# Expert weights in transfers of 2 MB into pairs of ring slots

## The diff under test

In the loop, SyncE issues one transfer for two neighbouring units, 2 MB, into two neighbouring slots, once the second of the two is counted as used. Each partition gets two pieces of 8 KB, which lie 1 MB apart in memory. The transfer raises the semaphore of the pair's first slot alone; TensorE waits on it for either unit of the pair, and keeps a wait on the unit's own semaphore for the first expert, whose twelve single transfers are as they were.

```diff
+    def moe_pair(j):
+
+        s = (N_PRE + j) % SLOTS
+        return ring[:, s:s + 2, :] if j < SLOTS else more_ring[:, j - SLOTS:j - SLOTS + 2, :]
+
...
         def stream(i, expert):
-            for j in range(MOE_UNITS):
-                sp.wait_ge(S["unit_used"], moe_used(i - 1, j))
-                src = moe_w[bass.ds(expert, 1), j].rearrange("e p n -> (e p) n")
-                nc.sync.dma_start(moe_place(j), src).then_inc(moe_sem(j), 16)
+            for j in range(0, MOE_UNITS, 2):
+                sp.wait_ge(S["unit_used"], moe_used(i - 1, j + 1))
+                src = moe_w[bass.ds(expert, 1), j:j + 2].rearrange("e j p n -> (e p) j n")
+                nc.sync.dma_start(moe_pair(j), src).then_inc(moe_sem(j), 16)
...
         def unit_here_moe(i, n):
-            pe.wait_ge(moe_sem(n), moe_full(i, n))
+            pe.wait_ge(moe_sem(n), moe_full(FIRST, n))
+            pe.wait_ge(moe_sem(n - n % 2), moe_full(i, n - n % 2))
```

## What the kernel has to compute

```python
def clamped_swiglu(gu):
    glu = jnp.minimum(gu[..., :D_FF], SWIGLU_LIMIT)
    lin = jnp.clip(gu[..., D_FF:], -SWIGLU_LIMIT, SWIGLU_LIMIT)
    return glu * jax.nn.sigmoid(SWIGLU_ALPHA * glu) * (lin + 1)

def moe_ffn(h, w_router, b_router, w_gate_up, b_gate_up, w_down, b_down):
    logits = (h @ w_router + b_router).astype(jnp.float32)
    top_val, top_idx = lax.top_k(logits, TOP_K)
    gate = jax.nn.softmax(top_val, axis=-1)
    ...
    def expert_block(args):
        tok, e = args
        gu = h[tok] @ w_gate_up[e] + b_gate_up[e]        # 1024 x 2048
        return clamped_swiglu(gu) @ w_down[e] + b_down[e]  # 1024 x 1024
    ...
```

## The kernel as it stood

| what | value |
|---|---|
| time, median of 3 | 1286.9 us (1286.53 to 1288.95) |
| profiled execution, its own time | 1288.51 us |
| profiled execution, span | 1286.6 us |
| TensorE busy | 1178.8 us (92%) |
| VectorE busy | 509.7 us (40%) |
| ScalarE busy | 189.1 us (15%) |
| read from memory | 456.11 MB, 357 GB/s over the span |
| chain that ended last | TensorE 59%, DMA 23%, VectorE 7%, SyncE's queue 3% |
| transfers `ring<-in_moe_w` | 192 of 1 MB, median 22.9 us from issue to landing |

### Its profile

How to read it: one execution, slowest core, us unless ns; L and a number is a source line. 1 busy time by engine, 2 the same in 40 slices (tenths; PEclk the granted TensorE clock), 3 DMA queues, 4 the chain that set the end, 5 groups by cost and what they waited for, 6 DMA issues and landing times.

```text
span 1286.6 us, 34313 instructions
## 1 busy us (share of the span) xinstructions
PE 1178.8 (92%) x14725; PEld 637.2 (50%) x14725; DVE 509.7 (40%) x1164; ACT 189.1 (15%) x505; POOL 72.7 (6%) x120
## 2 busy tenths in 40 slices
PE   4799899997999999999999999999999997899994
PEld 1696666686444454444444444444444442344441
DVE  0113255545454434343434344334344433333346
ACT  2123444404200000000000100000000000000002
POOL 2006022160000000000000000000000000000000
PEclk9899799999999999999999999999999998999998
DMA  9935287372899999999999999999999999999993
GB/s 321 343 103 194 80 287 268 138 268 82 300 399 421 421 421 419 419 422 422 423 421 420 419 420 423 422 422 421 419 420 422 422 422 421 420 421 422 422 422 140
DMA packets 77790, 459.59 MB, mean 357 GB/s; under 512 B 9124, under 2 KB 10804, under 8 KB 27712
## 3 DMA queue, kind: packets, MB, share of 16 engines
q1 hardware_dynamic: 69552, 437.98, 83.6%
q0 software_dynamic: 5072, 13.60, 3.1%
q10 hardware_dynamic: 3088, 6.84, 1.6%
HBM read 456.11 MB, written 3.19 MB: 357 GB/s over the span
## 4 chain that ended last, share of the span: by engine, by line
PE 59%; DMA 23%; DVE 7%; SPq 3%; issue 2%; ACT 2%; DVEq 0%; ACTq 0%
PE ps L1910 23%; DMA more_ring<-in_moe_w 23%; PE ps L1925 7%; PE ps L1892 5%; PE ps L1600 5%; PE ps L1957 3%; PE ps L1813 3%; SPq L541 3%; PE ps L1562 2%; PE ps L1769 1%; PE ps L1545 1%; PE ps L1697 1%; DVE gate_of L1366 1%; PE ps L1640 1%; DVE sig L1382 1%
## 5 line engine op out<-in xcount | busy, mean ns | idle before, releaser
L1910 PE MATMUL ps<-ring,xT 128*32 128x256 f32 x6240 | 371.0, 382 | 6.0 <-DMA ring<-in_moe_w 5.3
L1910 PEld LDWEIGHTS ps<-ring,xT 128*32 128x32 f32 x6240 | 188.0, 110 | 155.9 <-issue 37.4
L1925 PE MATMUL ps<-more_ring,aT 128*32 128x512 f32 x1920 | 221.3, 593 | 14.1 <-DMA more_ring<-in_moe_w 14.1
L1423 DVE TENSOR_TENSOR acc<-acc,ps 128x1024 f32<-128x1024 f32 x93 | 113.6, 1221 | 133.4 <-PE ps L1957 133.4
L1910 PE MATMUL ps<-more_ring,xT 128*32 128x256 f32 x2080 | 121.3, 380 | 12.3 <-DMA more_ring<-in_moe_w 12.3
L1925 PEld LDWEIGHTS ps<-more_ring,aT 128*32 128x32 f32 x1920 | 60.9, 110 | 139.4 <-issue 112.2
L1892 PE MATMUL ps<-hq,token_of 128*32 128x256 f32 x1608 | 93.7, 380 | 11.9 <-DVE gate_of L1366 11.6
L919 ACT ACTIVATE sig<-glu 128x256 f32<-128x256 f32 x70 | 28.5, 408 | 496.1 <-DVE glu L1379 496.1
L1379 DVE TENSOR_SCALAR glu<-ps 128x256 f32<-128x256 f32 x70 | 28.7, 410 | 181.3 <-PE ps L1910 181.3
L1910 PEld LDWEIGHTS ps<-more_ring,xT 128*32 128x32 f32 x2080 | 64.9, 110 | 63.9 <-DMA more_ring<-in_moe_w 22.5
L1892 PEld LDWEIGHTS ps<-hq,token_of 128*32 128x32 f32 x1608 | 50.7, 110 | 66.9 <-DVE gate_of L1366 27.5
(11 more groups left out here) (323 smaller groups left out, 981.4 us busy)
## 6 DMA issues: line engine op xcount, KB each, us to landing
ring<-in_moe_w SPq DMA_DIRECT2D x192, 1024.0 KB, 22.9
more_ring<-in_moe_w SPq DMA_DIRECT2D x192, 1024.0 KB, 24.2
ring<-in_ada_w SPq DMA_DIRECT2D x24, 1024.0 KB, 6.8
ring<-in_in_w SPq DMA_DIRECT2D x6, 960.0 KB, 13.6
latT<-in_cache_lat_t POOLq DMA_DIRECT2D x8, 512.0 KB, 3.7
lat<-in_cache_lat POOLq DMA_DIRECT2D x8, 512.0 KB, 3.9
ring<-in_out_w SPq DMA_DIRECT2D x4, 1024.0 KB, 6.0
x<-in_x_in ACTq DMA_DIRECT2D x3, 512.0 KB, 13.7
```

The lines of the kernel that those rows point to most:

```text
L1423: nc.vector.tensor_tensor(acc[:, t, :], acc[:, t, :], z_pair(t), ALU.add).then_inc(S["z_added"], 1)
L1910: ins = nc.tensor.matmul(out.rearrange("p (a n) -> p a n", a=8), xT[:, g, 2 * j + k, :], w[:, k, :, q, :], start=False, stop=(j == 3 and k ...
L1925: ins = nc.tensor.matmul(out[q * SUB:(q + 1) * SUB, :], a_of(kt0 + k, g), w[:, k, c, :], start=(n == 8 and k == 0), stop=(n == 11 and k == 1))
```

## Measured

Change in run time: +0.29%.

With the pairs the kernel takes 1291.31 us, the median of 8 runs (1290.66 to 1292.9), against 1288.66 us (1286.49 to 1292.03) for the kernel before in the same eight rounds. The ratio is 1.0029, with a 95% interval of 1.002 to 1.0038, so it is slower, by 2.6 to 4.9 us. (The ratio and its interval are estimated from all the runs; it is not the quotient of the two medians, which is 1.0021.) The profiled execution of the kernel after took 1292.9 us with a span of 1291.1 us.

A forecast was written before the change was run, and what follows sets the result against it. The prediction took the kernel as bound by the weight stream from about 365 to 1267 us. It summed 1286.9 - 8.4 + 1.9 + 1.5 = 1282 us and went to 1283 us, range 1273 to 1291.

The forecast's parts named there:

- the price of a completion packet: DMA engines in the loop: 186 fewer marks each, at 45 ns (30 to 60), shorten the weight stream by 8.4 us.
- the way to slower: Weight stream: marks overlap with data, rate stays 421 GB/s, only end and start remain, 1291 us; chance of slower 0.25.
- The end: Behind the last landing: both last units land together, so two units of TensorE's work follow in place of one, +1.9 us.
- The start: Start of the stream, short of free slots: a transfer waits for a second released slot, +0 to 2.5 us, 1.5 summed.
- The middle: Elsewhere in the stream: transfers are 24.2 us in flight, nearly ten units deep; one slot held longer doesn't drain the queue.

## Looking back

### Why the prediction was wrong

It was 1283 us, a gain; the kernel became slower, 1291.31 us against 1288.66 us (ratio 1.0029, 1.002 to 1.0038). The sum started from 1286.9 us, the median of three runs of the kernel before; beside the change it took 1288.66 us, so 1.8 us of the distance are no effect of the change.

**The main cause.** A pair makes both sides of the ring wait for its second unit, while the stream's rate stays as it was: the landings of the loop's first and last expert lie 903.4 us apart before and after. At the end TensorE has the products of two units left behind the last landing in place of one: from the last landing to the end the kernel took 19.3 us before and 21.1 us after. With the last expert alone put back to single transfers it was 19.3 us again. The rest, a last landing 0.9 us later between the two traces (counted from the first expert product), was there when the loop's first expert had landed and never grew. The kernel with 1 MB transfers and only the waits of the change was as slow as the change (1.0029, 1.0018 to 1.004). Within these intervals that is the whole of the effect, shown without one larger transfer.

**The step that failed: the price of a completion packet.** I took the 16 packets under 512 B of each transfer for marks with a price of 30 to 60 ns, no row having one, and got 8.4 us from 186 fewer of them on each engine. The price was nothing that shows. In the packet records of the kernel before, which were there to be read, a packet of 4 bytes takes 9.4 ns and one of 8 KB 314 ns, so even counted in full 186 would have given 1.7 us (an estimate). And not even that showed: with 2307 small packets in place of 4613 between 480 and 1200 us the queue moved 301.94 MB in place of 302.39. With pairs from the fifth expert of the loop to the last but one, the landings from place 6 to the end lay 751.4 us apart, with single transfers 751.3, 751.5 and 751.9 us in three kernels. The Trainium skill, "DMA: Bandwidth & Descriptors", says in its section on the anatomy of one DMA, which describes transfers from GpSimd, that on trn2 the bubble of the semaphore write is tiny, about one cycle. By that rule the term is next to nothing, and these runs, with transfers from SyncE, agree.

**What warned of it.** The DMA share stood at 1.01 beside 421 GB/s, so the times of packets add up to more than the stretch and overlap. The prediction named this as the way to slower, with 1291 us, and gave it too little weight. That 1291 us is so near the 1291.31 us measured is in part luck: 1286.9 + 1.9 + 2.5 us gives it, with the kernel before 1.8 us too fast and the start at its upper bound of 2.5 us where the trace shows 0.9, and the two errors cancel. Eight packets of 314 ns are 2.51 us for 1 MB on one engine, more than the 2.49 us that 1 MB took; so on the mean the trace left no gap between transfers that a larger one could close.

**The end, right.** +1.9 us was forecast, +1.8 us came. With single transfers, but all four units of the last expert's down weights waited for together, the end grew by 7.5 us and the kernel by 0.6% (1.0045 to 1.0075). There is no slack at the end that takes up such a delay.

**The start, about right, its size not settled.** Up to 2.5 us were forecast, 1.5 in the sum. The trace shows 0.9 us. In three kernels without pairs in the first four experts of the loop, the last landing came 944.7, 944.7 and 945.9 us after the first expert product, in four with coarser waits there 946.7 to 947.0 us: 0.8 to 2.3 us apart. But with the loop's first expert put back alone, the time was still 0.01 to 0.2% over the kernel before, and its own last unit landed 43.2 us after the first expert product (42.5 before), although it was issued at the same distance as before. With the first four put back, and the last, the cost was gone (0.9995, 0.9986 to 1.0004). In the 50 us behind the first expert product the three kernels had moved 16.38 to 16.77 MB, the four 15.85 to 16.15 MB, and from the loop's first expert on the landings kept their distance. So it belongs to the first few experts, where the stream runs at 334 GB/s for want of slots. Which waits make it, and how much of it is scatter (1.2 us between executions whose code is the same up to there, more than the 0.9 us), stays open.

**The middle, right.** A transfer was in flight for over 20 us, and a slot that comes free one unit later didn't matter. After the wide block at place 19 the DMA engines did fall to 351 GB/s for 5 us in the trace after, and the next expert still landed 31.0 us later, 31.2 before.

### What to carry to other kernels

Here the queue was about ten transfers deep and the DMA share at one, and going from 1 to 2 MB was no lever. Before such a change, hold the time of the data packets against the time of the bytes: where they fill it, as here, there is no gap to win. What the larger transfer did change is the grain of the waits on both sides of the ring, and its price was read at the two ends of the stream, one unit of work behind the last landing above all. If the larger grain is wanted for another reason, give the first few and the last item the fine one: pairs for 26 of 31 experts cost nothing measurable.

### What the runs showed of the hardware

A transfer over 64 partitions isn't half of one over 128. With each unit in two transfers of 64 partitions, the packets still of 8 KB and all issued by one engine in turn, a packet took 488 ns in place of 314 and the stream ran at 271 GB/s between 600 and 1200 us in place of 421; the kernel took 1724.35 us (at best 1655.1) in place of 1287.36. The rate was not steady: between 1400 and 1600 us it was 321 GB/s. The Trainium skill, "SBUF — State Buffer", says in its section on issuing two DMAs to hit both halves that the ports are picked by the partition span of a single transfer, that two transfers can't be fused, and that only one over all 128 partitions reaches all ports. The slower packets and the lower rate agree with it; which engines met at which port no run here shows.

During a wait of 8.06 us at the end TensorE's clock went to the lower of its two levels: the granted clock was 0.50 of 2.4 GHz from 1259.9 to 1270 us, over the first 4.5 us of the work behind the wait, and 1.00 after it. The 64 products took 146 ns each, where 32 of the same shape at the full clock took 115 ns each. The delay cost 7.5 us where the products held back were 5.4 us long.
